# Turning the samples' new values pair by pair, and moving the first samples' scores ahead of the first turn of weights

**Profiler page.** How to read it: one execution, slowest core, us unless ns; L and a number is a source line. 1 busy time by engine, 2 the same in 40 slices (tenths; PEclk the granted TensorE clock), 3 DMA queues, 4 the chain that set the end, 5 groups by cost and what they waited for, 6 DMA issues and landing times.

```text
span 2616.8 us, 40872 instructions
## 1 busy us (share of the span) xinstructions
PE 2567.1 (98%) x16934; PEld 2446.2 (93%) x16934; DVE 1421.4 (54%) x1434; ACT 531.8 (20%) x1077; POOL 714.7 (27%) x404
## 2 busy tenths in 40 slices
PE   7999999999999999999999999999999999999997
PEld 7999999999999999988888888769999999999996
DVE  8333446445544444476777777754644454444445
ACT  4000221000000000043444444442100000000012
POOL 4333323323223333222111111013332332233331
PEclk9999999999999999999999999999999999999999
DMA  4111111111111111112110111651111111111111
GB/s 142 41 49 49 43 48 49 41 49 42 42 47 49 49 49 45 45 67 93 42 39 36 42 42 42 203 179 41 49 41 49 49 41 41 49 49 49 49 44 67
DMA packets 62523, 149.06 MB, mean 57 GB/s; under 512 B 5666, under 2 KB 28962, under 8 KB 62370
## 3 DMA queue, kind: packets, MB, share of 16 engines
q1 hardware_dynamic: 56130, 130.35, 15.6%
q10 hardware_dynamic: 6240, 16.36, 1.6%
HBM read 128.91 MB, written 17.78 MB: 56 GB/s over the span
## 4 chain that ended last, share of the span: by engine, by line
PE 93%; DVE 4%; issue 2%; ACT 1%; POOL 0%; DMA 0%; DVEq 0%; ACTq 0%; POOLq 0%
PE bank L527 28%; PE bank L531 28%; PE bank L530 27%; PE bank L775 3%; PE bank L713 3%; PE bank L746 2%; DVE total L1307 1%; DVE h_lo L1298 1%; DVE rstd L1312 1%; PE bank L716 0%; DVE h_lo L1381 0%; DVE prod L1548 0%; PE bank L847 0%; DVE y_rows L1375 0%; PE bank L878 0%
## 5 line engine op out<-in xcount | busy, mean ns | idle before, releaser
L527 PE MATMUL bank<-h_hi,w_hi 128*128 128x352 f32 x3648 | 1192.0, 327 | 16.2 <-DVE h_lo L1298 9.2
L531 PE MATMUL bank<-h_hi,w_lo 128*128 128x352 f32 x3648 | 1176.9, 323 | 0.0
L530 PE MATMUL bank<-h_lo,w_hi 128*128 128x352 f32 x3648 | 1172.3, 321 | 0.0
L503 POOL CAST w_hi<-raw 128x1024 fp32r<-128x1024 f32 x196 | 221.4, 1130 | 1848.2 <-PE bank L527 1803.5
L527 PEld LDWEIGHTS bank<-h_hi,w_hi 128*128 128x128 f32 x3648 | 685.4, 188 | 27.3 <-issue 18.2
L530 PEld LDWEIGHTS bank<-h_lo,w_hi 128*128 128x128 f32 x3648 | 689.6, 189 | 0.7
L531 PEld LDWEIGHTS bank<-h_hi,w_lo 128*128 128x128 f32 x3648 | 686.6, 188 | 0.0
L505 POOL TENSOR_TENSOR w_lo<-raw,w_hi 128x1024 fp32r<-128x1024 f32 x196 | 486.9, 2484 | 15.7
L1435 DVE TENSOR_TENSOR x<-x,bank 128x1056 f32<-128x1056 f32 x174 | 218.2, 1254 | 321.5 <-PE bank L531 319.1
L527 PE MATMUL bank<-a_hi,w_hi 128*128 128x352 f32 x1056 | 343.5, 325 | 2.3 <-POOL w_lo L505 2.3
L530 PE MATMUL bank<-a_lo,w_hi 128*128 128x352 f32 x1056 | 340.7, 323 | 0.0
(11 more groups left out here) (123 smaller groups left out, 1623.8 us busy)
## 6 DMA issues: line engine op xcount, KB each, us to landing
raw<-weights SPq DMA_DIRECT2D x196, 512.0 KB, 3.5
x_spill<-x ACTq DMA_DIRECT2D x8, 528.0 KB, 6.1
k_out<-k_t ACTq DMA_DIRECT2D x8, 528.0 KB, 2.9
v_out<-v_t ACTq DMA_DIRECT2D x8, 528.0 KB, 2.7
x<-x_spill SPq DMA_DIRECT2D x8, 528.0 KB, 7.2
pages_hi<-cache_k SPq DMA_DIRECT2D x8, 512.0 KB, 6.1
pages_hi<-cache_v SPq DMA_DIRECT2D x8, 512.0 KB, 7.4
pages_lo<-cache_k SPq DMA_DIRECT2D x8, 512.0 KB, 6.9
```

The source lines that it names most:

```text
L503: nc.gpsimd.tensor_copy(w_hi[ring][:, :], raw[slot][:, :]).then_inc(w_high, 1)
L527: mm = nc.tensor.matmul(o, w_hi[w][:, c0:c0 + P], hi, start=first, stop=False)
L530: nc.tensor.matmul(o, w_hi[w][:, c0:c0 + P], lo, start=False, stop=False)
L531: return nc.tensor.matmul(o, w_lo[w][:, c0:c0 + P], hi, start=False, stop=last)
```

**Timings so far.**

| what | value |
|---|---|
| median of 3 runs | 2623.48 us (2622.92 to 2625.59) |
| profiled execution, its own time | 2618.95 us |
| its span in the profile | 2616.8 us |
| TensorE matmul (PE) busy | 2567.1 us, 98% |
| weight load (PEld) busy | 2446.2 us, 93% |
| VectorE (DVE) busy | 1421.4 us, 54% |
| ScalarE (ACT) busy | 531.8 us, 20% |
| GpSimd (POOL) busy | 714.7 us, 27% |
| granted TensorE clock | 0.997 of full speed |
| chain that ended last | PE 93%, DVE 4%, issue 2%, ACT 1% |

**Reference program.**

```python
def stick_breaking(q, k, v, q_pos, k_pos, bias):
    z = jnp.einsum('bqhd,bkhd->bhqk', q, k) * scale + bias[None, :, None, None]
    mask = (k_pos[None, :] < q_pos[:, None])[None, None]
    log_keep = jnp.where(mask, jax.nn.log_sigmoid(-z), 0.0)
    after = lax.cumsum(log_keep, axis=3, reverse=True) - log_keep
    w = jnp.where(mask, jnp.exp(jax.nn.log_sigmoid(z) + after), 0.0)
    return jnp.einsum('bhqk,bkhd->bqhd', w, v)

# attention layer: q, k, v = split(h @ w_qkv); past k and v of the samples come from the page pool
k_all = jnp.concatenate([k_past, k], axis=1)
v_all = jnp.concatenate([v_past, v], axis=1)
x = x + stick_breaking(q, k_all, v_all, ...) @ w_o
```

**Modification.** In every pair, `turn_v` gets one more transpose, of the 32 sample columns of `v_t`, and ScalarE copies its result into `v_new` (`copy_new`); `v_s`, its copies, `turn_new` and their semaphores go. The wait for `att_out` moves from the values of step 0 to `turn_v`, since the new transpose writes into `attended`. In step 0 of the last pair `sample_scores(0)` stands ahead of `turn` on TensorE and `sample_sigmoids(0)` ahead of `copy_first` on ScalarE. On VectorE the memset of `q_rows` moves ahead of the loop over the pairs and `sample_q(0)` to the start of the last pair. The diff without the lines that only remove `v_copied` and `s_vturned`:

```diff
@@ -251,7 +251,6 @@
 
         q_s = sb("q_s", [P, KC, NS])
         k_s = sb("k_s", [P, KC, NS])
-        v_s = sb("v_s", [P, KC, NS])
         after_s = top[0]
         q_t = [sb(f"q_t{n}", [P, T]) for n in range(2)]
         k_t = [sb(f"k_t{n}", [P, T]) for n in range(2)]
@@ -272,7 +271,7 @@
         pages_at = [at(h_at, "pages_hi", [P, KC, T], f32), at(h_at + size([P, KC, T], f32), "pages_lo", [P, KC, T], f32)]
         top[0] = sample_at
         q_rows = sb("q_rows", [P, KC * (P + 2 * NT)])
-        v_new = sb("v_new", [NS, D])
+        v_new = sb("v_new", [NS, KC, P])
         o_rows = sb("o_rows", [P, D // 2])
         beta_s = sb("beta_s", [P, PAST + NS])
         keep_s = sb("keep_s", [P, PAST + NS])
@@ -750,20 +747,20 @@
             def turn_v(count):
                 pe.wait_ge(lin_taken, count(CHUNKS, CHUNKS))
                 pe.wait_ge(first_copied, count(PER_HEAD, FIRST_0))
+                pe.wait_ge(att_out, count(2, OUT_0))
+                nc.tensor.transpose(attended[0:NS, 0:P], v_t[:, SEQ:T], ident[:, :])
                 for b in range(QT):
                     mm = nc.tensor.transpose(turned[b // 4][:, b % 4 * P:(b % 4 + 1) * P],
                                              v_t[:, b * P:(b + 1) * P], ident[:, :])
                 mm.then_inc(v_turned, 1)
 
-            def values(count, s, u, new_values=False):
+            def values(count, s, u):
 
                 i = TILE[s]
                 if u == 0:
                     pe.wait_ge(first_copied, count(PER_HEAD, 2 * s + 2 + FIRST_0))
-                    if new_values and s == 0:
-                        pe.wait_ge(s_vnew, 2)
                     if s == 0:
-                        pe.wait_ge(att_out, count(2, OUT_0))
+                        pe.wait_ge(s_vnew, count(1, 1))
                     elif s == 4:
                         pe.wait_ge(att_out, count(2, 1 + OUT_0))
                 else:
@@ -822,21 +819,10 @@
             for pair in range(KC - 1):
                 attend(pair_count(pair), pair_count(pair + 1), pair % 2)
 
-            def turn_new():
-
-                pe.wait_ge(v_copied, KC)
-                pe.wait_ge(att_out, 2 * (KC - 1) + OUT_0)
-                for c in range(KC):
-                    to = (sample_bank, attended)[c // 4]
-                    mm = nc.tensor.transpose(to[0:NS, c % 4 * P:(c % 4 + 1) * P], v_s[:, c, :], ident[:, :])
-                mm.then_inc(s_vturned, 1)
-
             def sample_scores(bp):
 
                 if bp:
                     pe.wait_ge(s_out, bp)
-                else:
-                    pe.wait_ge(s_vnew, 1)
                 pe.wait_ge(s_set, bp + 1)
                 for b in range(2):
                     pe.wait_ge(page_k_in[2 * (bp % 2) + b], (bp // 2 + 1) * 32)
@@ -869,7 +855,7 @@
                 for r in range(0, P, 32):
                     g = r // 32 % 2
                     nc.tensor.matmul(sample_bank[r:r + 32, :], w_ts[0:NS, PAGES, r:r + 32],
-                                     v_new[:, 512 * g:512 * g + 512], start=True, stop=False, skip_group_check=True)
+                                     v_new[:, 4 * g:4 * g + 4, :].rearrange("p c t -> p (c t)"), start=True, stop=False, skip_group_check=True)
                 for b in range(2):
                     pe.wait_ge(page_v_in[2 * (bp % 2) + b], (bp // 2 + 1) * 32)
                 for page in range(PAGES):
@@ -894,19 +880,20 @@
                         scores(count, s + 1, 1)
                     if s == 0:
                         turn_v(count)
-                        turn_new()
                     elif WIDE[s - 1]:
                         values(count, s - 1, 1)
                     if s % 2:
                         sample_turn(bp)
                     elif s:
                         sample_out(bp - 1)
+                    else:
+                        sample_scores(bp)
                     turn(count, s, 0)
                     if s % 2:
                         sample_values(bp)
-                    else:
+                    elif s:
                         sample_scores(bp)
-                    values(count, s, 0, True)
+                    values(count, s, 0)
                     if WIDE[s]:
                         turn(count, s, 1)
                 sample_out(NB // 2 - 1)
@@ -1138,7 +1125,11 @@
                 act.wait_ge(lin_taken, count(CHUNKS, CHUNKS))
                 act.dma_start(v_out[ds(count(1, 0), 1), :, :].rearrange("o p t -> p (o t)"),
                               v_t[:, :]).then_inc(v_stored, 16)
-                new_tokens(count, v_s, v_t, v_copied)
+
+            def copy_new(count):
+
+                act.wait_ge(v_turned, count(1, 1))
+                act_op(v_new[:, ds(count(1, 0), 1), :].rearrange("p o t -> p (o t)"), attended[0:NS, 0:P]).then_inc(s_vnew, 1)
 
             def sigmoids(count, s, par):
                 for h in range(2):
@@ -1175,6 +1166,8 @@
                     elif after is not None:
                         bias_of(after, 1 - par)
                         sigmoids(after, 0, 1 - par)
+                    if s == 0:
+                        copy_new(count)
                     if s == 4:
                         take_attended(count, 3, 1, 1)
                     copy_first(count, s)
@@ -1198,11 +1191,6 @@
                     attend(pair_count(i, q), pair_count(i, q + 1), q)
             attend(pair_count(KC - 2), pair_count(KC - 1), 0)
 
-            def copy_new():
-                act.wait_ge(s_vturned, 1)
-                for n, bank_n in enumerate((sample_bank, attended)):
-                    act_op(v_new[:, 512 * n:512 * n + 512], bank_n[0:NS, :]).then_inc(s_vnew, 1)
-
             def sample_sigmoids(bp):
                 act.wait_ge(s_scored, bp + 1)
                 if bp:
@@ -1232,19 +1220,21 @@
                     if s + 1 < STEPS:
                         sigmoids(count, s + 1, 1)
                     if s == 0:
-                        copy_new()
+                        copy_new(count)
                     if s == 4:
                         take_attended(count, 3, 1, 1)
                     if s == STEPS - 1:
                         split_early(range(3))
                     if s % 2:
                         sample_copy(bp)
+                    if s == 0:
+                        sample_sigmoids(bp)
                     copy_first(count, s)
                     if s == STEPS - 1:
                         split_early(range(3, KC - 1))
                     if s % 2:
                         sample_rows(bp)
-                    else:
+                    elif s:
                         sample_sigmoids(bp)
                 take_attended(count, STEPS - 1, 0, 0)
 
@@ -1581,6 +1570,8 @@
             weigh(first, 0, 0)
             for n in range(CHUNKS - 2, CHUNKS):
                 take(first, n, 0, None)
+            V.memset(q_rows[:, :], 0.0).then_inc(made, 1)
+            dve.wait_ge(made, 6)
             with dve.Fori(0, (KC - 2) // 2) as i:
                 for q in range(2):
                     attend(pair_count(i, q), pair_count(i, q + 1), q)
@@ -1622,7 +1613,7 @@
                 last.then_inc(s_out, 1)
 
             def attend_last(count):
-                V.memset(q_rows[:, :], 0.0).then_inc(made, 1)
+                sample_q(0)
                 for s in range(STEPS):
                     bp = s // 2
                     if s and WIDE[s - 1]:
@@ -1630,8 +1621,6 @@
                     weigh(count, s, 1)
                     if s == 0:
                         copy_v(count)
-                        dve.wait_ge(made, 6)
-                        sample_q(0)
                     elif s % 2 == 0:
                         sample_take(bp - 1)
                         sample_q(bp)
```

More of the change, by code:

```diff
@@ L355, in build @@
         k_copied = sem("k_copied")
-        v_copied = sem("v_copied")
         k_stored = sem("k_stored")
@@ L397, in build @@
         s_full = sem("s_full")
-        s_vturned = sem("s_vturned")
         s_vnew = sem("s_vnew")
@@ L1515, in take @@
                     dve.wait_ge(v_stored, reuse(16, 16))
-                    dve.wait_ge(v_copied, reuse(1, 1))
                 bank_n = 0 if reuse is not None else FIRST_BANK[n]
@@ L1650, in _ @@
             dve.wait_ge(k_copied, KC + 1)
-            dve.wait_ge(v_copied, KC)
             dve.wait_ge(k_stored, 16 * KC + 16)
```

**Forecast.** The prediction took TensorE, 98% busy, to bound the kernel; its terms, -1.0 for the last pair, +0.4 for the others and +0.96 for the memset, summed to +0.4 us: 2623.8 us, 8 in 10 between 2621.0 and 2626.5.

**After the run.** Change in run time: +0.17%.

The kernel is slower by a little: 2627.96 us (median of 20 runs, 2624.20 to 2632.95) against 2623.59 us (20 runs, 2618.00 to 2629.14), a ratio of 1.0017 with a 95% interval of 1.0010 to 1.0023, so 2.6 to 6.0 us. Single executions of one kernel differ by up to 11 us among themselves.

What follows compares the result with a forecast made beforehand.

Steps and rivals of the forecast that it cites:

- What bounds the kernel where the change acts: Whole kernel: TensorE is busy 98% of the span; the change acts in two places where it waits for another engine.
- The memset in the first pair: First pair, ahead of v_rows on VectorE: TensorE already waits 0.65 us there, so the memset costs its 0.96 us.
- The last pair: Last pair: scores wait for K pages, the turn comes no earlier, but samples' sigmoids come sooner for VectorE; -1.0 us.
- The other pairs: Seven pairs: one more transpose each, 0.13 us, 0.9 at most; part vanishes in waits, so +0.4 us.
- The rival that was named: Last pair: K pages land at 1675.5 us or later, TensorE stands before the scores, 2 us lost, 2627 us; no chance given.

**Why the prediction was wrong.**

The main cause: the memset of `q_rows`, moved from the last pair to the place ahead of the loop, is paid in the first pair, and at almost four times its own duration. Put there alone, in the kernel before, it made the kernel 2626.19 us against 2622.43 (ratio 1.0013, 1.0004 to 1.0023). In the kernel after with the first samples' scores put back behind the first turn of the weights (the transposes that follow a stand of TensorE), the place of the memset alone decides: 2629.29 us where the change has it, and 2623.69, against 2623.70 before the change, with the memset some 10 us earlier, where VectorE stood idle for ScalarE. From the first pair's last take of `v_t` (VectorE's copy of projected values out of PSUM) to the second pair's first one it is 59.09 us in the kernel after and 55.39 before; these 3.70 us lie within the 2.6 to 6.0 us that the whole change lost.

- **What bounds the kernel where the change acts.** TensorE's stands (waits) at the first turn of the weights were named rightly, 0.65 us in the first pair and 2.41 in the last, both for VectorE's copy of `v_rows`.
- **The memset in the first pair, booked at +0.96 us: the step that failed.** It was seen that TensorE already waits there, and that the memset comes ahead of `v_rows` on VectorE; the mechanism was right and the size was not. Three things add up, in times counted from the first pair's last take of `v_t`, which is 0.30 us later in the kernel after. The scan behind the memset began 1.61 us later (1204.37 against 1202.46): 0.96 us of memset, the rest mostly VectorE's idle time ahead of it (0.18 us) and behind it, for its end (0.38). Then the product took 1.88 us and not 1.23, and it now began while GpSimd's cast ran. That makes 2.27 us at the turn. Then TensorE, having stood 2.81 us, ran at half clock, and from the turn to the second pair's first take it took 51.50 us and not 50.07: another 1.43. Sum 3.70.
- **The last pair, booked at -1.0 us.** The step was that the scores, set ahead of the turn, wait for the K pages, but that VectorE then no longer waits for the samples' sigmoids. The first half was right: the forecast put the landing at 1674 to 1675.5 us in the trace of before, and counted in that trace's time the scores began at 1674.8 us in the kernel with the memset moved early and at 1676.65 in the kernel after. The second half held only when the pages came early: VectorE's wait for the sigmoids, 1.04 us before the change, was gone with the early memset and 3.54 us in the kernel after. No gain came of it. In the three profiles with the scores ahead, the stretch from the last take of `v_t` to the first sample values is 17.15 us (early memset, pages waited for 2.09 us), 17.91 (early memset and V pages held back, 2.85 us) and 20.64 (kernel after, 3.93 us and then half clock), against 17.20 before. With the memset moved alone, the scores behind the turn and the new values still turned together, it is 16.24 us. So the memset out of this line was worth 0.96 us here, and the scores in front seem to give that back, by the stand for the pages and 1.04 us in which TensorE waits for ScalarE's copies behind the samples' sigmoids. This second price is read from single profiles: with the memset early, the medians are 1.0010 (1.0001 to 1.0020) with the scores ahead and 0.9997 (0.9988 to 1.0006) with them behind, and the intervals overlap.
- **The other pairs, booked at +0.4 us.** Nothing in the profiles: six pairs took 400.85 us and 400.88 before. One more transpose and a copy vanish in the waits.
- **The rival that was named: pages at 1675.5 us or later, the last pair 2 us slower, 2627 us in all.** Its condition was met in the profile of the kernel after (1676.65), and the time came out near its price, but most of that is luck: with the scores put back the kernel still took 2629.29 us, and with the memset moved early instead it took 2625.13.

With the first pair at its measured 3.70 and the rest at zero, the same sum gives 2627.3 us; measured were 2627.96. The range ended at 2626.5, since a term was taken at the duration of one instruction, when TensorE was already waiting for what that instruction delays. What the scores in front add in the median, and with them the last 0.7 us, stays open.

**What to carry to other kernels.**

An instruction that moves out of one busy line goes into another: look for the place where its engine stands idle (here 3.9 us of VectorE, a few instructions earlier), not for the first one outside the loop. Where TensorE already waits for the line that gets longer, the price is the delay and what the clock does behind the longer stand; read both from a stretch where it happened. A hole on the critical engine is filled only by work whose data are there: when TensorE was ready for the moved scores, the pages were still 2 to 4 us away, and what came behind them in its order waited too (in the kernel after `v_rows` was copied by 1679.1 us, and the turn that needs it began at 1684.50).

**What the runs showed of the hardware that was not expected.**

- The granted clock showed 1.00 and, behind some stands, 0.50. At the first turn of the weights and at the moved scores it fell behind stands of 2.81 (twice), 2.91, 2.51, 2.52 and 3.93 us; it did not behind 2.41, 2.09 and 2.85 us. At the end of the last pair all seven profiles have a stand of 1.73 us: behind it the clock fell in the kernel after and the four kernels made from it, and not in the kernel before and that kernel with the memset moved alone. In the two kernels with the scores put back it fell at 1692 us too, where the longest stand of the 4 us before was 0.89. So the length of a stand alone did not tell it. At half clock eight transposes took 1.94 us and not 1.06, and 32 score matmuls 3.58 and not 1.93.
- VectorE and GpSimd hold each other up. The product of 1023 columns took 1.23 us when it began ahead of GpSimd's cast, and 1.88 us when it began 1.2 us into it; GpSimd's subtraction took 3.21 us when it began inside that product, and 2.37 in the kernel before. In the kernel before, a scan of 895 columns that began inside the subtraction took 4.12 us, elsewhere in the same trace 2.02. Its rows:

```profile
1206.97 2.37 POOL L505 TENSOR_TENSOR w_lo<-raw,w_hi 128x1024 fp32r<-128x1024 f32 x1
1207.11 4.12 DVE L1548 TENSOR_TENSOR_SCAN prod<-keep 128x895 f32<-128x895 f32 x1
...
1676.08 2.02 DVE L1548 TENSOR_TENSOR_SCAN prod<-keep 128x895 f32<-128x895 f32 x1
```

  The Trainium skill, SBUF — State Buffer, section "SBUF: two separate sides", says that the two engines share a port pair that is locked for a whole instruction, so that the second one waits; it names VectorE instructions with two SBUF inputs against a GpSimd instruction that reads SBUF. The trace agrees: the scan lost 2.1 us beside a subtraction of 2.37, and ended 1.89 us behind the subtraction's end (1211.23 against 1209.34), about the 2.02 that it takes elsewhere.
- The last of the first four K pages of 512 KB landed 5.7 to 7.7 us after its issue in the seven profiles, and with the V pages held back it was no sooner (6.7 us). What delays it in one profile and not in another stays open.
